# Ordered first loads, later gate/up prefetch, and a reordered end of the mixer in a decoder block

### What is the reference?

```
proj = x @ w_in                          # 1024 -> 5120 columns
c_b, c_c, c_x, q, k, v, g_a, g_b = split(proj)
y_conv = (c_b * conv3(c_c * c_x)) @ w_out_conv
y_attn = attention(q, k, v) @ w_out_attn
mix = (sigmoid(g_a) * y_conv + sigmoid(g_b) * y_attn) @ w_o
x = layer_norm(alpha * x + mix)          # ln1_g, ln1_b
route: softmax over 4 groups, best group; in it the best 2 of 8 experts
h = silu(x @ w_gate[e]) * (x @ w_up[e]) * weight
x = layer_norm(alpha * x + h @ w_down[e])
```

### What does the change do?

- x's halves get a semaphore each, and TensorE transposes half by half. Pair 0 loads its first 128 columns in one DMA, waits for both halves of x, and then loads its other 128 columns in two DMAs of 256 KB. Pair 1 is issued when the first 128 columns have landed. Unit 0 is split in two steps of half the rows each on ScalarE and VectorE, between the banks of x, and its matmuls wait for each step.
- The seven small loads move to GpSimd's queue, behind lo_done of 2, the taps first. VectorE waits for them, and scales wr, in step 10 of the first 28 instead of ahead of step 0.
- The eight gate/up prefetches follow pairs 5, 7, 9, 10, 11, 12, 13 and 22 instead of 2, 3, 5, 6, 8, 9, 11 and 12.
- The last branch units run ahead of the merge before the last; one quarter of the loop is written out for this on every engine.
- The column sums move to unit 12 of TensorE, ahead of its wait for ScalarE's evacuations, into bank 3; VectorE copies them out in step 13.

```diff
-                    + [x for j in range(JP - 1) for x in (("ca", j), ("ga", j + 1), ("gb", j + 1), ("wo", j))]
-                    + [("ca", JP - 1), ("wo", JP - 1)])
+                    + [x for j in range(JP - 2) for x in (("ca", j), ("ga", j + 1), ("gb", j + 1), ("wo", j))]
+                    + [("ca", JP - 2), ("ga", JP - 1), ("gb", JP - 1), ("ca", JP - 1), ("wo", JP - 2), ("wo", JP - 1)])
...
+        U1 = UNITS - 12
...
# SyncE
+                if (kind, idx) == sequence[0]:
+                    sp.dma_start(dst[:, :, 0:P], win_v[:, :, START[kind]:START[kind] + P]).then_inc(first_in, 16)
+                    for t in range(TT):
+                        sp.wait_ge(x_in[t], 16)
+                    for k in (0, KC // 2):
+                        sp.dma_start(dst[:, k:k + KC // 2, P:GRP],
+                                     win_v[:, k:k + KC // 2, START[kind] + P:START[kind] + GRP]).then_inc(s, 16)
...
+                if n == 1:
+                    sp.wait_ge(first_in, 16)
                 load_pair(n % NRAW, *sequence[n])
-                if n == 1:
-                    for dst, src in ((wr[:, :, 0:NG], wrg_v), (wr[:, :, NG:NL], wre_v),
...
-                if n >= NRAW and n % 3 != 1 and ahead:
...
+                if n in (5, 7) or n >= 9:
+                    load_ahead()
...
+            for n in range(U1 // 2, len(sequence)):
                 sp.wait_ge(lo_done, 2 * (n - NRAW + 1))
                 load_pair(n % NRAW, *sequence[n])
+                if n == U1 // 2 + 1:
+                    load_dn_one(0, JP - 2)
+                elif ahead:
+                    load_ahead()
...
# GpSimd
+            pool.wait_ge(lo_done, 2)
+            for dst, src in ((convw[:, :, 0], convw_v[:, :, 0]), (convw[:, :, 1], convw_v[:, :, 1]),
+                             (convw[:, :, 2], convw_v[:, :, 2]), (gcol[:, :], gcol_v), (bcol[:, :], bcol_v),
+                             (wr[:, :, 0:NG], wrg_v), (wr[:, :, NG:NL], wre_v)):
+                pool.dma_start(dst, src, allow_slow_non_contiguous=True).then_inc(small_in, 16)
...
# ScalarE
+            for b in range(2):
+                x_high(b)
+            act.wait_ge(first_in, 16)
+            first_high(0).then_inc(first_hi, 1)
+            for b in range(2, 4):
+                x_high(b)
+            first_high(1).then_inc(hi_done, 1)
+            for n in range(1, NSPL):
                 high(n)
...
+            for i in range(UPJ):
+                high(U1 + i + NSPL)
+                if i in (1, 2):
+                    y_high(JP - 2, i - 1)
+                if i == 5:
+                    act.wait_ge(unit_done, U1 + 6)
+                    gates()
             for m in range(2):
+                act.wait_ge(unit_done, UNITS - 3 + m)
                 y_high(JP - 1, m)
...
# VectorE (x_low and first_low in the same order as on ScalarE)
-            dve.wait_ge(consts, N_CONSTS)
-            dve.wait_ge(small_in, N_SMALL)
...
             for n in range(U0):
+                if n == UA - 2:
+                    dve.wait_ge(consts, N_CONSTS)
+                    dve.wait_ge(small_in, N_SMALL)
+                    link(dve.tensor_tensor(wr[:, :, NL:2 * NL], wr[:, :, 0:NL], bb, ALU.mult))
+                    dve.tensor_tensor(wr[:, :, 0:NL], wr[:, :, 0:NL], gb, ALU.mult).then_inc(wrb_done, 1)
+                if n == UA + 1:
+                    dve.wait_ge(bias_ps, 1)
+                    dve.tensor_copy(rsum_b[:, :], bank[3][:, 0:2 * NL]).then_inc(bias_read, 1)
...
# TensorE
+                    if n == 0 and k % (KC // 2) == 0:
+                        pe.wait_ge(*((lo_done, 1) if k else (first_lo, 1)))
...
-            pe.wait_ge(x_in, 16 * TT)
-            for b in range(KC // 2):
-                for k in (2 * b, 2 * b + 1):
-                    for t in range(TT):
+            for t in range(TT):
+                pe.wait_ge(x_in[t], 16)
+                for b in range(KC // 2):
+                    for k in (2 * b, 2 * b + 1):
                         mm = pe.transpose(...)
...
                     if n == UA:
+                        pe.wait_ge(consts, N_CONSTS)
+                        pe.wait_ge(wrb_done, 1)
+                        for k in range(KC):
+                            mm = pe.matmul(bank[3][:, 0:2 * NL], ones[:, :], wr[:, k, :],
+                                           start=(k == 0), stop=(k == KC - 1))
+                        mm.then_inc(bias_ps, 1)
                         pe.wait_ge(evac_a, UA)
+                    if n == UA + 3:
+                        pe.wait_ge(bias_read, 1)
...
+            gate_units(JP - 2, U1 + 2)
             for m in range(2):
-                merge(JP - 1, m, 2, m == 1)
+                branches(U1 + 6, m)
+            for m in range(2):
+                merge(JP - 2, m, U1 + 8)
+            for m in range(2):
+                merge(JP - 1, m, U1 + 10, final=m == 1)
```

More of the change, by code:

```diff
@@ L186, in hybrid_block @@
         e_in, e_out = (rt[:, i, :, 0:NG + 1] for i in (11, 12))
-        x_in = sem("x_in")
+        x_in = [sem(f"x_in{t}") for t in range(TT)]
         small_in = sem("small_in")
@@ L369, in _ @@
                         load_dn_one(0, j)
-            for n in range(len(sequence) - 2, len(sequence)):
+            for n in range(U1 // 2, len(sequence)):
                 sp.wait_ge(lo_done, 2 * (n - NRAW + 1))
                 load_pair(n % NRAW, *sequence[n])
+                if n == U1 // 2 + 1:
+                    load_dn_one(0, JP - 2)
+                elif ahead:
+                    load_ahead()
+            assert not ahead
             load_dn_one(0, QE - 1)
@@ L680, in _, with x_low @@
             link(dve.memset(u_t[:, :, 0:2], 0.0))
-            for b in range(KC // 2):
+            def x_low(b):
                 dve.wait_ge(xh_done, b + 1)
@@ L746, in _ @@
                         y_low(j, i - 2)
-            for m in range(2):
-                y_chunk(JP - 1, m)
+            for i in range(UPJ):
+                if i < 2:
+                    y_chunk(JP - 2, i, U1)
+                if i >= 6:
+                    y_chunk(JP - 1, i - 6, U1 + 6)
+                low(U1 + i + NSPL)
+                if i in (2, 3):
+                    y_low(JP - 2, i - 2)
             for m in range(2):
@@ L1060, in _, with branches, merge @@
                 mm.then_inc(unit_done, 1)
[L1062 to L1072, removed]
+            def branches(n, m, more=0):
+                pe.wait_ge(lo_done, more + n + m + 1)
+                product(bank[6 + m][:, 0:SEQ], n + m, range(CC), zh, zl)
+                product(bank[6 + m][:, SEQ:2 * SEQ], n + m, range(CC, KC), oh, ol).then_inc(unit_done, 1)
+            def merge(j, m, at, more=0, final=False):
+                n = at + m
+                pe.wait_ge(lo_done, more + n + 1)
                 pe.wait_ge(yl_done, 2 * j + m + 1)
@@ L1087, in _, with gate_units @@
             pe.wait_ge(zl_done, CC)
[L1088 to L1096 removed]
+            def gate_units(j, n, more=0):
+                pe.wait_ge(sig_done, 2 * j + 2)
+                for i in range(4):
+                    pe.wait_ge(lo_done, more + n + i + 1)
+                    half = i // 2
+                    product(bank[4 + i % 2][:, half * SEQ:(half + 1) * SEQ], n + i, range(KC),
+                            xh, xl).then_inc(unit_done, 1)
+            with pe.Fori(0, JP - 2) as j:
+                for m in range(2):
+                    branches(U0, m, UPJ * j)
+                gate_units(j, U0 + 2, UPJ * j)
                 for m in range(2):
[L1098 removed]
+                    merge(j, m, U0 + 6, UPJ * j)
             for m in range(2):
[L1100 to L1108 removed]
+                branches(U1, m)
+            gate_units(JP - 2, U1 + 2)
+            for m in range(2):
+                branches(U1 + 6, m)
[3 more added lines that the diff above has]
+                merge(JP - 1, m, U1 + 10, final=m == 1)
             def transpose_tile(t):
```

82 lines of the change are left out of this document (41 added, 41 removed).

### What does the profiler show before the change?

One profiled execution on the slowest core, in us unless ns is written; L12 is line 12 of the kernel. 1 busy time (PEld: TensorE's weight loads), 2 busy tenths in 40 slices (PEclk: granted clock), 3 DMA queues, 4 the chain that ended last, 5 costly groups with the idle time before them and its releaser, 6 DMA issues.

```text
span 435.2 us, 6918 instructions
## 1 busy us (share of the span) xinstructions
PE 374.5 (86%) x2737; PEld 271.3 (62%) x2737; DVE 162.6 (37%) x334; ACT 131.7 (30%) x225; POOL 11.8 (3%) x34
## 2 busy tenths in 40 slices
PE   7889899999999999995989559579399397499994
PEld 7789898988999999994545215225235153154543
DVE  3444677775455545546722002002002011021216
ACT  4244455544534444345212102102103031021110
POOL 3000000000000000010010000000000000000004
PEclk9999999999999999997999959869879799599999
DMA  8889884646467675979089999999999999999922
GB/s 287 230 292 363 295 289 168 244 161 211 148 212 261 188 265 178 375 302 379 3 291 424 421 420 418 422 419 421 419 419 418 419 421 419 420 413 420 339 94 96
DMA packets 54505, 134.75 MB, mean 310 GB/s; under 512 B 6608, under 2 KB 39376, under 8 KB 42704
## 3 DMA queue, kind: packets, MB, share of 16 engines
q1 hardware_dynamic: 53904, 132.29, 80.4%
q0 software_dynamic: 576, 2.10, 1.2%
HBM read 133.33 MB, written 1.05 MB: 309 GB/s over the span
## 4 chain that ended last, share of the span: by engine, by line
PE 50%; DMA 29%; DVE 9%; SPq 4%; ACT 3%; issue 2%; POOL 1%; DVEq 0%; POOLq 0%; ACTq 0%
DMA dn<-in_w_down 27%; PE bank L961 21%; PE bank L1204 9%; PE bank L1078 5%; PE bank L1177 3%; PE bank L1154 3%; PE bank L1055 3%; SPq L355 2%; PE bank L1211 2%; DVE wl L645 2%; DMA raw<-in_w_in 2%; SPq L328 1%; ACT wh L495 1%; PE bank L1123 1%; PE bank L969 1%
## 5 line engine op out<-in xcount | busy, mean ns | idle before, releaser
L645 DVE TENSOR_TENSOR wl<-raw,wh 128x1024 fp32r<-128x1024 f32 x56 | 68.3, 1224 | 69.2 <-ACT wh L495 69.0
L961 PE MATMUL bank<-xh,wh 128*128 128x256 f32 x288 | 82.9, 288 | 3.8 <-ACT qT L540 2.6
L961 PE MATMUL bank<-xl,wh 128*128 128x256 f32 x288 | 81.5, 283 | 0.0
L961 PE MATMUL bank<-xh,wl 128*128 128x256 f32 x288 | 81.4, 283 | 0.0
L495 ACT ACTIVATE wh<-raw 128x1024 fp32r<-128x1024 f32 x56 | 58.7, 1056 | 66.8 <-PE bank L961 32.5
L1204 PE MATMUL bank<-dn,hT 128*32 128x512 f32 x256 | 40.5, 790 | 38.4 <-DMA dn<-in_w_down 38.4
L961 PEld LDWEIGHTS bank<-xh,wh 128*128 128x128 f32 x288 | 55.2, 192 | 6.5 <-issue 4.8
L1177 PE MATMUL bank<-gu,xg 128*32 128x512 f32 x512 | 56.6, 594 | 0.0
L961 PEld LDWEIGHTS bank<-xl,wh 128*128 128x128 f32 x288 | 55.2, 192 | 0.2 <-issue 0.2
L961 PEld LDWEIGHTS bank<-xh,wl 128*128 128x128 f32 x288 | 55.2, 192 | 0.0
L1204 PEld LDWEIGHTS bank<-dn,hT 128*32 128x32 f32 x256 | 10.2, 139 | 62.5 <-issue 62.1
(11 more groups left out here) (184 smaller groups left out, 418.2 us busy)
## 6 DMA issues: line engine op xcount, KB each, us to landing
gu<-in_w_gate SPq DMA_DIRECT2D x32, 1024.0 KB, 15.2
gu<-in_w_up SPq DMA_DIRECT2D x32, 1024.0 KB, 17.2
dn<-in_w_down SPq DMA_DIRECT2D x28, 1024.0 KB, 18.3
raw<-in_w_in SPq DMA_DIRECT2D x40, 512.0 KB, 4.8
raw<-in_w_o SPq DMA_DIRECT2D x8, 512.0 KB, 4.8
dn<-in_w_down SPq DMA_DIRECT2D x8, 512.0 KB, 8.3
raw<-in_w_out_conv SPq DMA_DIRECT2D x4, 512.0 KB, 3.6
raw<-in_w_out_attn SPq DMA_DIRECT2D x4, 512.0 KB, 4.6
```

The lines of the kernel that those rows point to most:

```text
L645: dve.tensor_tensor(wl[:, s, :].rearrange("p (k c) -> p k c", k=KC), raw[:, pair % NRAW, :].rearrange("p (k c) -> p k c", k=KC) [:, :, n % ...
L961: mm = pe.matmul(dst, w[:, k, :], v[:, i, :], start=(i == 0 and w is h and v is high_in), stop=(i == len(ks) - 1 and w is l))
```

### What were the times without the change?

| what | us |
|---|---|
| median of 3 runs (lowest, highest) | 436.94 (436.87, 439.67) |
| the profiled execution's own time | 436.95 |
| its span, from first to last instruction | 435.2 |
| TensorE busy in the span | 374.5 |
| chain that ended last: TensorE, DMA | 50%, 29% |

### What was predicted before the run?

Two stages, TensorE-bound mixer then DMA-bound experts at 419 GB/s, with routing between, so mixer savings reach the end. 436.95 - 1.7 (unit 3) - 1.6 (column sums) = 433.6 us; range 431.5 to 436.5.

### Faster or slower?

Run time went down by 0.62%.

The changed kernel takes 434.97 us (median of 6 runs, 434.37 to 436.70), the kernel before beside it on the same chip 437.01. The ratio is 0.9938, with a 95% interval of 0.9913 to 0.9964: 2.7 us less, between 1.6 and 3.8. (Ratios compare undisturbed runs only, so they need not be the quotient of the medians, which differ by 2.0 us here.) The forecast of 433.6 is a ratio of 0.9923 and lies inside. The profiled execution of after took 434.58 us with a span of 432.8 (before: 435.2).

A forecast was written before the change was run, and what follows sets the result against it.

The forecast's parts named there:

- The direction and the passing through: Mixer to end: each microsecond saved before the last merge moves the expert stream and total equally; the stream starts 3.3 us earlier.
- Column sums: TensorE before the last merge: moved into unit 12's wait for ScalarE, they gain 1.83 less 0.2, or 1.6 us.
- rival 3: Step 10 and unit 12: small loads arrive too late for wr's scaling, making the kernel slower; near 450 possible, chance 0.05.
- The last branches ahead of a merge: Mixer's end: the merge before the last covers the wait for y; cost and gain 0, uncovered 1.8 us.
- Unit 3: TensorE's early units: pair 2 lands sooner, so unit 3 starts at 21.2 instead of 22.9, a gain of 1.7 us.
- lo_done of 2: VectorE's first two units: subtracted by 13.3, when pair 2 is issued, only 0.3 us before the old 13.56.
- c: DMA engines, early loads: delay of pair 2 by the small loads in GpSimd's queue, taken as 1.25 us, bounds 0 to 3.9.
- rival 2: Early loads: small loads crowd pair 2 out, c from 1.9 to 3.9, time 434.3 to 436.3 us; chance 0.17.
- rival 1: Early loads: small loads slip past pair 2, c under 0.6, time 432.4 us at c = 0, or 431.5; chance 0.36.
- Pair 1, the step that was missed: Early loads: pair 1, issued later, is in time if landed by 12.2; a microsecond later costs nothing, unit 2 starting about 16.4.
- the prediction's sign of being wrong: TensorE's early units: prediction fails if unit 3's wait is gone or as long as before; expected at most 1.8 us.
- The gate load behind pair 2: SyncE's early loads: removing this 1 MB load shortens the landing of pair 2's second half from 7.3 to 4.7 us.

The follow-up runs named there:

- e4: The changed kernel with the old order of the last units (merge, last branch units, last merge), sums still in unit 12; ratio 0.9947.
- e7: The changed kernel with 14 + 4 filler matmuls keeping TensorE busy in the routing; ratio 0.9866, median 432.01 us.
- e12: The kernel before, unedited, profiled a second time; one execution, 437.45 us.
- e11: The changed kernel, unedited, profiled a second time; one execution, 432.54 us.
- e1: The changed kernel with GpSimd's small loads let go after eight subtracted units (lo_done 8) instead of two; ratio 0.9924.
- e5: The changed kernel with first loads issued without waits and small loads let go after eight units (e1 and e2 together); ratio 0.9898.
- e8: The changed kernel with the edits of e1, e2 and e7 together; ratio 0.9863, 431.86 us.
- e2: The changed kernel with pair 0 and pair 1 issued at once, without SyncE's waits; ratio 0.9913.
- e3: The changed kernel with all load edits undone (first loads, small loads, prefetch), keeping the sums in unit 12 and the unit order; ratio 0.9979.
- e10: The kernel before with only e7's filler matmuls in the routing added; ratio 0.9932.
- e6: The changed kernel with the eight gate/up prefetches back behind pairs 2, 3, 5, 6, 8, 9, 11 and 12; ratio 1.0007.
- e9: The changed kernel with the seven small loads back in SyncE's queue, behind pair 1; ratio 1.0054.

### Why was the prediction right, step by step?

**The direction and the passing through.** The prediction said that a microsecond in the mixer is a microsecond of the total and summed 3.3 us. The mixer's end came 3.07 and 3.14 us earlier, and the time fell by 2.7 us (1.6 to 3.8). From the first gate load of the third group to the end of the span nothing changed: 216.9 and 217.4 us in before's two profiles, 217.1 and 216.7 in the changed kernel's. What reaches the end differs by execution, because the gather in between runs for a time at the lower clock. The sum had no term for that; it accounts for 0.5 us of the 0.9 between the 3.3 and the profiled pair's 2.4 (436.95 to 434.58).

**Column sums.** Forecast 1.83 less 0.2; measured 1.82 (47.53 to 49.35) less 0.18. VectorE's scaling is ready well ahead of the 47.53 at which they start, and did not wait for the small loads, which settles rival 3 (too late):

```profile
43.12 2.44 DVE L690 TENSOR_TENSOR wl<-raw,wh 128x1024 fp32r<-128x1024 f32 x2 [4.33 <-ACT wh L517]
45.48 0.45 DVE L757 TENSOR_TENSOR wr<-wr,bcol 128x288 f32<-128x288 f32 x1
45.97 0.46 DVE L758 TENSOR_TENSOR wr<-wr,gcol 128x288 f32<-128x288 f32 x1
```

**The last branches ahead of a merge.** Cost 0 as forecast, and e4's trace showed the covered wait at 1.82.

**Unit 3, forecast 21.2, measured 21.55 and 19.83**, and 21.11 and 21.13 in e4 and e7, which start like the changed kernel. The place is right, but that 21.55 comes so near is luck: two terms were off, and they offset each other. The prediction's 1.7 us were 0.3 from an earlier issue of pair 2 and 1.4 from a shorter landing. In the first pair of profiles the issue gave 1.38 and the landing nothing (7.9 us in both); between e12 and e11 the issue gave 1.04 and the landing 0.73. Its own sign, a second half that lands in 5 to 6.5 us, missed in the first profile (7.5) and held in e11, e4 and e7 (5.2 to 6.0).
- *lo_done of 2* was put at 13.3; pair 2 was issued at 12.18, in e11 at 12.74. The bank 0 of x that was to come 0.8 us later came no later in the first profile (ScalarE starts at 6.62, before at 6.69). The term behind it, 0.17 us for a transpose, was taken from one execution whose 16 transposes took 2.74 us to the next work; in after they took 1.96 (5.13 to 7.09), and in e12, the kernel before, 1.89. In e4 and e7 they took 2.94: there bank 0 did come 0.8 us later (7.51), and pair 2 was issued at 13.07, near the forecast. So the term's size changes from execution to execution.
- *c*, the delay of pair 2, was taken as 1.25. Issue of the pair to landing, less 0.41 between the issues and the clean 4.7 of the earlier trace rows, gives 2.8 in the first profile, 0.5 in e11, 1.1 in e4 and 1.4 in e7. The forecast lies between, and its band of 0.6 to 1.9 holds two of the four: rival 2's delay was there in one execution and rival 1's in another. With the small loads out of the way it is 0.9 in e1, -0.2 in e5 and 1.1 in e8. So they explain only part of c at most; the rest differs from execution to execution with no edit, and these runs do not say why.

**Pair 1, the step that was missed.** "It is in time if it lands by 12.2, and a microsecond later costs nothing either" had the right slack and never priced the landing itself. Behind the first columns' landing it came at 14.55, 2.35 us past that mark, and unit 2 waited 1.33. In the first profile and in e11 that cost nothing in the end, since unit 3 started 1.48 us behind pair 2's landing in both. In e4 and e7 pair 1 landed near 15.75, unit 2 waited 1.64 and 1.65 us, and unit 3 followed it without a wait, 0.4 and 0.1 us later than pair 2 alone would have let it. So there the prediction's sign of being wrong, that unit 3's wait is gone, did show: the wait had moved to unit 2. e2, e5 and e8 show that the new waits of SyncE make it: without them pair 1 landed between 12.67 and 13.06, with them between 13.85 and 15.90.

**The gate load behind pair 2, a wrong mechanism.** The prediction read the 7.3 us of pair 2's second half as the work of the gate load behind it and expected the gain there. That 7.3 was one execution's: with the same gate load behind it the second half took 5.6 to 5.9 us in e3, e10 and e12 (7.1 in e6), and without one 7.5 in after. In e6 that load was back and pair 2 landed no later; pair 3 did. The gain of the new prefetch places is real, and is as large as the whole change's (0.9938 against 1.0007 without it), but it lies one pair further on: with the old places unit 5 did not start before 27.53 us in any of the five profiles, wherever unit 3 started. The prediction gave it 0 in itself.

**The queue.** The small loads hold SyncE's queue for over 9 us, and what that costs depends on where they stand. In before they are issued while nothing else is ready to go, and pair 2 went out 1.1 us late (13.56 for 12.46). In e9, behind the later issue of pair 1, they cost pair 2 5.5 us. So the move is worth most together with the new waits ahead of pair 1. The Trainium skill ("DMA: Bandwidth & Descriptors", section "Issuing engines are not separate DMA queues") says that another queue saves only the time to issue, usually small beside the transfer. That they still share the engines can't be read from these runs: pair 2 took 5.5 to 7.9 us to land beside the small loads and 4.9 to 6.2 without them. "Usually small" does not hold here: in e9 the load of gcol took 2.88 us to issue and landed 1.4 us after that.

### What carries over to other kernels?

Before a wait is priced, put the landing time of everything behind it on the timeline, not only of the load that is late now; and ask of a bulk load which transfer comes after it in the queue, for in these runs that is the one it delayed. Many small strided loads in the queue that feeds the first tiles can hold it far longer than their bytes suggest (0.16 MB, 9.0 us in e9), and one look at the queue's timeline shows it. A term that rests on one execution's landing has that landing's spread as its bound: profile both kernels twice before crediting a microsecond, and where an idle engine's granted clock falls ahead of a critical stage, try filler work there first.

### What did the runs show of the hardware?

- The same 3,840 rows are fewer packets in GpSimd's queue. From e9 to after, which differ in these loads alone, that queue grew by 240 packets and 0.16 MB, 16 rows to a packet, while SyncE's hardware queue lost 3,952. The page's queue lines of e9, then of after:

```profile
q1 hardware_dynamic: 54944, 132.29, 79.6%
q0 software_dynamic: 576, 2.10, 1.2%
```
```profile
q1 hardware_dynamic: 50992, 132.13, 80.2%
q0 software_dynamic: 816, 2.26, 1.6%
```

- In SyncE's queue in e9 two of the small loads took 3.38 and 2.88 us to issue, the one of 128 KB and the one behind it, where the others took 0.43 to 0.55. In all five profiles with the loads in this queue (before, e3, e9, e10, e12) the last of the long issues ended 0.3 to 0.7 us before pair 1, ahead of them in the queue, had landed. That they waited for pair 1 is one reading of this; no run tests it.
- The gather of the same 32 matmuls took between 5.26 and 6.57 us in the eleven profiles in which TensorE was left idle in the routing, and 3.81 in all three in which filler kept the clock at 1.00.
